# One pass over the gMLP's v weights per tile in place of two, in an eight-core transformer trunk

**Trace summary.** How to read it: one execution, slowest core, us unless ns; L and a number is a source line. 1 busy time by engine, 2 the same in 40 slices (tenths; PEclk the granted TensorE clock), 3 DMA queues, 4 the chain that set the end, 5 groups by cost and what they waited for, 6 DMA issues and landing times.

```text
span 7066.7 us, 86934 instructions; the slowest of 8 cores (6932.8 to 7066.7 us)
## 1 busy us (share of the span) xinstructions
PE 5691.2 (81%) x32564; PEld 2655.7 (38%) x32564; DVE 2569.9 (36%) x3510; ACT 2024.9 (29%) x3109; POOL 685.5 (10%) x743
## 2 busy tenths in 40 slices
PE   4887465779999845557999999577899997678996
PEld 2333122334444312223444444254344443444442
DVE  0232323333344223224244142545242343654233
ACT  1211222322223112223212232365132221554212
POOL 1010000110111000001110100101111110001000
PEclk9999677889999967778999999788899998888887
DMA  8666577866655557777655554655666655455543
GB/s 132 93 89 89 84 113 107 108 78 77 80 74 73 79 87 100 110 103 108 84 70 99 86 76 62 115 138 119 90 92 84 79 69 71 108 130 92 69 62 72
DMA packets 893411, 645.08 MB, mean 91 GB/s; under 512 B 36324, under 2 KB 867812, under 8 KB 892744
## 3 DMA queue, kind: packets, MB, share of 16 engines
q0 software_dynamic: 872400, 611.94, 60.4%
q1 hardware_dynamic: 20600, 27.58, 1.2%
HBM read 1161.15 MB, written 16.78 MB: 167 GB/s over the span
## 4 chain that ended last, share of the span: by engine, by line
PE 68%; DMA 19%; DVE 5%; ACT 4%; issue 3%; POOL 0%; DVEq 0%; POOLq 0%; SPq 0%; ACTq 0%
PE ps L426 32%; PE ps L447 17%; DMA wslot<-w_ada 10%; PE ps L611 3%; PE ps L519 2%; DMA g_L<-onesb 2%; DMA wslot<-ffn_gu 2%; PE ps L536 2%; DMA wslot<-KT_scr 2%; PE ps L756 2%; ACT N L340 2%; PE ps L716 1%; DMA wslot<-gmlp_w_in 1%; DVE a_rinv L791 1%; PE ps L810 1%
## 5 line engine op out<-in xcount | busy, mean ns | idle before, releaser
L426 PE MATMUL ps<-hT,wslot 128*128 128x512 bf16 x11264 | 2516.3, 387 | 31.9 <-ACT hT L332 15.9
L426 PEld LDWEIGHTS ps<-hT,wslot 128*128 128x128 bf16 x11264 | 1119.2, 99 | 1427.1 <-issue 228.8
L447 PE MATMUL ps<-hid,wslot 128*128 128x512 bf16 x5632 | 1256.1, 387 | 0.0
L436 DVE TENSOR_TENSOR hid<-ps,sg 128x512 bf16<-128x512 f32 x704 | 453.2, 686 | 1741.1 <-PE ps L426 1695.2
L434 ACT ACTIVATE sg<-ps 128x512 f32<-128x512 f32 x704 | 385.8, 595 | 1982.1 <-PE ps L426 1848.0
L447 PEld LDWEIGHTS ps<-hid,wslot 128*128 128x128 bf16 x5632 | 559.6, 99 | 692.4 <-issue 114.6
L121 POOL DMA_DIRECT2D wslot<-ffn_gu x352 | 307.7, 874 | 2537.5 <-DMA wslot<-ffn_gu 1141.7
L348 DVE SCALAR_TENSOR_TENSOR N<-ps,coef,N 128x512 f32<-128x512 f32 x384 | 287.7, 749 | 711.4 <-PE ps L447 514.0
L357 ACT ACTIVATE sq<-N 128x512 f32<-128x512 f32 x336 | 211.8, 630 | 1157.5 <-DVE N L348 1157.5
L287 PE MATMUL ps<-cact,wslot 128*128 128x1 bf16 x2432 | 74.2, 164 | 494.5 <-DMA wslot<-w_ada 461.1
L536 PE MATMUL ps<-wslot,hT 128*128 128x512 bf16 x1024 | 302.4, 449 | 124.8 <-ACT g_vpre L543 91.4
(11 more groups left out here) (109 smaller groups left out, 3810.3 us busy)
## 6 DMA issues: line engine op xcount, KB each, us to landing
wslot<-ffn_gu POOLq DMA_DIRECT2D x352, 512.0 KB, 6.1
wslot<-gmlp_w_in POOLq DMA_DIRECT2D x96, 1024.0 KB, 12.5
wslot<-ffn_down POOLq DMA_DIRECT2D x64, 1408.0 KB, 12.0
wslot<-w_ada POOLq DMA_DIRECT2D x72, 1024.0 KB, 14.0
wslot<-gmlp_w_out POOLq DMA_DIRECT2D x32, 1024.0 KB, 11.3
wslot<-KT_scr POOLq DMA_DIRECT2D x24, 1280.0 KB, 8.2
wslot<-V_scr POOLq DMA_DIRECT2D x24, 1280.0 KB, 8.3
wslot<-attn_w_q POOLq DMA_DIRECT2D x16, 1024.0 KB, 9.8
```

Source lines behind the costliest of these rows:

```text
L426: k.op(k.pe, lambda pb=pb, kt=kt, li=li, coff=coff: nc.tensor.matmul(pb[:], view[:, kt, coff:coff + 128], hT[:, kt, li * TT:(li + 1) * TT] ...
L436: k.op(k.dve, lambda pu=pu, ti=ti, fc=fc, li=li: nc.vector.tensor_tensor(out=hid[:, fc, li * TT:(li + 1) * TT], in0=pu[:], in1=sg[ti][:], ...
L447: k.op(k.pe, lambda pb=pb, fc=fc, li=li, di=di: nc.tensor.matmul(pb[:], view[:, fc, di * 128:(di + 1) * 128], hid[:, fc, li * TT:(li + 1) ...
```

**Old kernel.**

| what | us |
|---|---|
| time, median of 2 runs | 7157.03 (6998.25 and 7315.81) |
| the profiled execution's own time | 7067.78 |
| its span, slowest core (the cores: 6932.8 to 7066.7) | 7066.7 |
| TensorE matmul busy | 5691.2 (81%) |
| VectorE busy | 2569.9 (36%) |
| ScalarE busy | 2024.9 (29%) |
| DMA queue of the weights, share of 16 engines | 60.4% |

**Task.**

```python
for l in range(DEPTH):                       # DEPTH = 4, N_A = 2, N_MOD = 9
    mod = (c_act @ w_ada[l] + b_ada[l]).reshape(B, 1, N_MOD, D)
    shift, scl, gate = ...                   # slices of mod
    h = x * (1.0 + scl[0]) + shift[0]
    y = swiglu(h, ffn_gu[l, 0], ffn_down[l, 0])
    x = layer_norm(ALPHA * x + 0.5 * gate[0] * y, ln_g[l, 0], ln_b[l, 0])
    h = x * (1.0 + scl[1]) + shift[1]
    if l < N_A:
        y = gmlp_mixer(h, ...)
    else:
        y = chunk_band_attention(h, ...)     # against one shared K/V made after layer N_A - 1
    x = layer_norm(ALPHA * x + gate[1] * y, ln_g[l, 1], ln_b[l, 1])
    h = x * (1.0 + scl[2]) + shift[2]
    y = swiglu(h, ffn_gu[l, 1], ffn_down[l, 1])
    x = layer_norm(ALPHA * x + 0.5 * gate[2] * y, ln_g[l, 2], ln_b[l, 2])

def gmlp_mixer(h, w_in, b_in, ln_g, ln_b, w_s, b_s, w_out):
    z = gelu(h @ w_in + b_in)                # h is 2048 x 1024, w_in is 1024 x 4096
    u, v = split(z, 2)                       # 2048 columns each
    v = layer_norm(v, ln_g, ln_b)
    v = v.reshape(B, S // 128, 128, 8, 256)  # windows of 128 positions
    s = einsum('gts,bnsgc->bntgc', w_s * mask, v) + b_s
    return (u * s) @ w_out
```

**Patch.** The gMLP goes over the v weights once per tile: for each loaded piece it computes all four windows. A tile then has 12 loads, and the normalization of windows 2 and 3 moves to behind the spatial products of windows 0 and 1. To hold four windows, g_vpre doubles (16 KB more per partition); to make room, the mean and the shift of LayerNorm are written over its sums, and the two buffers of silu live only in the feed-forward. LayerNorm's two matmuls are now issued in one step instead of two.

```diff
@@ LayerNorm, ln_finish @@
+        mean_t, nmr_t = s1[si], s2[si]
+
         def c1():
             p1, r1 = bank()
+            p2, r2 = bank()
             k.op(k.pe, lambda: nc.tensor.matmul(p1[:], ones32[:], s1[si][:], start=True, stop=True),
                  reads=[st_res[si], const_res], writes=[r1])
...
-        def c2():
-            p2, r2 = bank()
             k.op(k.pe, lambda: nc.tensor.matmul(p2[:], ones32[:], s2[si][:], start=True, stop=True),
                  reads=[st_res[si], const_res], writes=[r2])
...
+        def c2():
+            pass
@@ ffn @@
-        with nc.sbuf_tensor(f"hid{ci}", [128, NFC, 2 * TT], BF16) as hid:
+        with nc.sbuf_tensor(f"hid{ci}", [128, NFC, 2 * TT], BF16) as hid, \
+                nc.sbuf_tensor(f"sg{ci}", [128, NTMP, TT], F32) as sgt:
@@ gmlp @@
-            vpre = gsb("g_vpre", [128, 2, GH])
-            vpre_res = [[Res(fen) for _ in range(4)] for _ in range(2)]
+            vpre = gsb("g_vpre", [128, 4, GH])
+            vpre_res = [[Res(fen) for _ in range(4)] for _ in range(4)]
...
-                def vphase(wg):
+                def vphase():
                     for vc in range(4):
                         view, vres = wload((NDT, 512), [(0, NDT, 0, 512, w_in[:, :, GH + vc * 512:GH + (vc + 1) * 512])])
-                        for wi in range(2):
-                            w = wg * 2 + wi
+                        for w in range(4):
                             pb, pr = bank()
...
-                def chain_a(wi):
-                    sm = smal[:, wi, :]
+                def chain_a(w):
+                    wi = w % 2
+                    sm = smal[:, w, :]
...
-                vphase(0)
+                vphase()
                 chain_a(0)
                 chain_a(1)
                 uphase()
-                vphase(1)
                 yield
                 spatial(0, 0)
+                chain_a(2)
                 spatial(1, 1)
-                chain_a(0)
+                chain_a(3)
                 spatial(0, 2)
-                chain_a(1)
                 spatial(1, 3)
```

More of the change, by code:

```diff
@@ L173, in build_program @@
     NTMP = 2
-    sg = [sb(f"sg{i}", [128, TT]) for i in range(NTMP)]
-    sg_res = [Res() for _ in range(NTMP)]
     sq = [sb(f"sq{i}", [128, TT]) for i in range(2)]
@@ L180, in build_program @@
     st_res = [Res() for _ in range(2)]
-    mean_t = sb("mean_t", [128, TT])
     rstd_t = sb("rstd_t", [128, TT])
-    nmr_t = sb("nmr_t", [128, TT])
     stat_res = Res()
@@ L365, in ln_finish @@
         V = nc.vector
+        mean_t, nmr_t = s1[si], s2[si]
         def c1():
             p1, r1 = bank()
+            p2, r2 = bank()
             k.op(k.pe, lambda: nc.tensor.matmul(p1[:], ones32[:], s1[si][:], start=True, stop=True),
                  reads=[st_res[si], const_res], writes=[r1])
[L371 to L374, removed]
-        def c2():
-            p2, r2 = bank()
             k.op(k.pe, lambda: nc.tensor.matmul(p2[:], ones32[:], s2[si][:], start=True, stop=True),
                  reads=[st_res[si], const_res], writes=[r2])
+            k.op(k.dve, lambda: V.tensor_scalar(out=mean_t[:], in0=p1[:], scalar1=1.0 / D, scalar2=None, op0=ALU.mult),
+                 reads=[r1], writes=[st_res[si]])
+            k.op(k.act, lambda: nc.scalar.activation(out=nmr_t[:], in_=mean_t[:], func=AF.Square),
+                 reads=[st_res[si]], writes=[st_res[si]])
             k.op(k.dve, lambda: V.scalar_tensor_tensor(out=rstd_t[:], in0=p2[:], scalar=1.0 / D, in1=nmr_t[:],
                                                        op0=ALU.mult, op1=ALU.subtract),
-                 reads=[r2, stat_res], writes=[stat_res])
+                 reads=[r2, st_res[si]], writes=[stat_res])
+        def c2():
+            pass
         def c3():
@@ L394, in c4 @@
                                                        op0=ALU.mult, op1=ALU.mult),
-                 reads=[stat_res], writes=[stat_res])
+                 reads=[stat_res, st_res[si]], writes=[st_res[si]])
         def cn(dt):
@@ L401, in cn @@
             k.op(k.dve, lambda: V.tensor_tensor(out=nsl, in0=nsl, in1=nmr_t[:], op=ALU.add),
-                 reads=[stat_res], writes=[Nres[dt][gt]])
+                 reads=[st_res[si]], writes=[Nres[dt][gt]])
         deferred.extend([c1, c2, c3, c4] + [(lambda dt=dt: cn(dt)) for dt in range(NDT)])
@@ L409, in ffn @@
         fen = k.fence()
-        with nc.sbuf_tensor(f"hid{ci}", [128, NFC, 2 * TT], BF16) as hid:
+        with nc.sbuf_tensor(f"hid{ci}", [128, NFC, 2 * TT], BF16) as hid, \
+                nc.sbuf_tensor(f"sg{ci}", [128, NTMP, TT], F32) as sgt:
             hid_res = [[Res(fen) for _ in range(2)] for _ in range(NFC)]
+            sg = [sgt[:, i, :] for i in range(NTMP)]
+            sg_res = [Res(fen) for _ in range(NTMP)]
             for half in range(2):
@@ L433, in ffn @@
                             pu, ru = bu[li]
-                            k.op(k.act, lambda pg=pg, ti=ti: nc.scalar.activation(out=sg[ti][:], in_=pg[:], func=AF.Silu),
+                            k.op(k.act, lambda pg=pg, ti=ti: nc.scalar.activation(out=sg[ti], in_=pg[:], func=AF.Silu),
                                  reads=[rg], writes=[sg_res[ti]])
                             k.op(k.dve, lambda pu=pu, ti=ti, fc=fc, li=li: nc.vector.tensor_tensor(
-                                out=hid[:, fc, li * TT:(li + 1) * TT], in0=pu[:], in1=sg[ti][:], op=ALU.mult),
+                                out=hid[:, fc, li * TT:(li + 1) * TT], in0=pu[:], in1=sg[ti], op=ALU.mult),
                                 reads=[ru, sg_res[ti]], writes=[hid_res[fc][li]])
@@ L471, in gmlp @@
             Rr = gsb("g_R", [128, 1024], BF16)
-            smal = gsb("g_small", [128, 2, 4 * 6 + 2 + 2])
-            smal_res = [Res(fen) for _ in range(2)]
+            smal = gsb("g_small", [128, 4, 4 * 6 + 2 + 2])
+            smal_res = [Res(fen) for _ in range(4)]
             gbc_res, ws_res, L_res, R_res, r64_res, rtmp_res = (Res(fen) for _ in range(6))
@@ L542, in vphase @@
                                 reads=[r64_res, const_res], writes=[pr])
-                            k.op(k.act, lambda pb=pb, wi=wi, vc=vc: nc.scalar.activation(
-                                out=vpre[:, wi, vc * 512:(vc + 1) * 512], in_=pb[:], func=AF.Gelu),
-                                reads=[pr], writes=[vpre_res[wi][vc]])
-                def chain_a(wi):
-                    sm = smal[:, wi, :]
+                            k.op(k.act, lambda pb=pb, w=w, vc=vc: nc.scalar.activation(
+                                out=vpre[:, w, vc * 512:(vc + 1) * 512], in_=pb[:], func=AF.Gelu),
+                                reads=[pr], writes=[vpre_res[w][vc]])
@@ L549, in chain_a @@
+                def chain_a(w):
+                    wi = w % 2
+                    sm = smal[:, w, :]
                     for vc in range(4):
                         k.op(k.dve, lambda vc=vc: V.bn_stats(
-                            out=sm[:, vc * 6:(vc + 1) * 6], in_=vpre[:, wi, vc * 512:(vc + 1) * 512]),
-                            reads=[vpre_res[wi][vc]], writes=[smal_res[wi]])
+                            out=sm[:, vc * 6:(vc + 1) * 6], in_=vpre[:, w, vc * 512:(vc + 1) * 512]),
+                            reads=[vpre_res[w][vc]], writes=[smal_res[w]])
@@ L553, in chain_a @@
                     k.op(k.dve, lambda: V.bn_aggr(out=sm[:, 24:26], in_=sm[:, 0:24]),
-                         reads=[smal_res[wi]], writes=[smal_res[wi]])
+                         reads=[smal_res[w]], writes=[smal_res[w]])
                     k.op(k.dve, lambda: V.tensor_scalar(out=sm[:, 26:27], in0=sm[:, 25:26], scalar1=EPS, scalar2=None,
                                                         op0=ALU.add),
-                         reads=[smal_res[wi]], writes=[smal_res[wi]])
+                         reads=[smal_res[w]], writes=[smal_res[w]])
@@ L563, in chain_a @@
                                                                in1=sm[:, 26:27], op0=ALU.mult, op1=ALU.mult),
-                         reads=[smal_res[wi]], writes=[smal_res[wi]])
+                         reads=[smal_res[w]], writes=[smal_res[w]])
                     k.op(k.act, lambda: nc.scalar.activation(
-                        out=vpre[:, wi, :], in_=vpre[:, wi, :], func=AF.Identity, scale=sm[:, 26:27], bias=sm[:, 27:28]),
-                        reads=[smal_res[wi]], writes=vpre_res[wi])
@@ L568, in chain_a @@
-                    k.op(k.dve, lambda: V.tensor_tensor(out=vb[:, wi, :], in0=vpre[:, wi, :], in1=gbc[:], op=ALU.mult),
-                         reads=vpre_res[wi] + [gbc_res], writes=[vb_res[wi]])
+                        out=vpre[:, w, :], in_=vpre[:, w, :], func=AF.Identity, scale=sm[:, 26:27], bias=sm[:, 27:28]),
+                        reads=[smal_res[w]], writes=vpre_res[w])
+                    k.op(k.dve, lambda: V.tensor_tensor(out=vb[:, wi, :], in0=vpre[:, w, :], in1=gbc[:], op=ALU.mult),
+                         reads=vpre_res[w] + [gbc_res], writes=[vb_res[wi]])
```

**Outcome.** The edit saved 3.2% of the run time.

| what | before | after |
|---|---|---|
| time, median of all runs (us) | 7195.93 (10 runs, 6998.25 to 7430.39) | 6802.09 (11 runs, 6788.68 to 7597.36) |
| the profiled execution's own time (us) | 7067.78 | 6796.02 |
| its span, slowest core; the cores (us) | 7066.7; 6932.8 to 7066.7 | 6795.0; 6743.4 to 6795.0 |

The ratio after to before is 0.9676, 95% interval 0.9622 to 0.973: faster by 3.2%. By the lowest times, 6998.25 and 6788.68 us, it is 3.0%. In some executions of either program one die or both run at a lower granted clock, which is why the medians of all runs can lie far above the lowest; the ratio leaves those out.

The account below looks back on a forecast made before the run. The three weight slots, not TensorE, bound the two gMLP mixers. Savings of 82 and 75 us sum to 157 us, giving 6911 or 6841 us from 7067.78 or 6998.25 us; forecast 6890 us, range 6810 to 7020 us.

Parts of the forecast that it names:

- the slots and not the transfers were the limit: gMLP mixers: w_ada loads issue only once a slot frees, so TensorE stands 12 to 18 us on two transfers.
- the number of hooks stays and only moves: gMLPs: six hooks a tile instead of eight; the second's last tile, 158.6 us, becomes a 190 us tile.
- The exposed work of the two added windows: gMLP tile with hooks: each v period left exposes two more groups, 5.3 us each, 10.6 us in all.
- The moved normalization: gMLP windows 2 and 3: stays behind the same ScalarE work, so counted as nothing.
- LayerNorm's joined matmuls and the buffers: LayerNorm: joining its matmuls neither adds nor removes any, counted as nothing; the prediction gives the buffers no term.
- The sum by terms: Both gMLPs: 82 us saved in the second, 75 us in the first, 157 us together.
- the two periods that go: gMLP tile with hooks: two of its eight periods are removed, 48.3 us.
- The strongest way to the other side: gMLP tiles with hooks stay at 228 us, extra 1.8 tiles cost 69 us each, about 7190 us; slower had 0.04.

**Why the prediction was right, and where its sum fell short.**

**The outcome and its cause.** I forecast 6890 us, 157 us less, with 0.58 for faster by over 2%. The time was 6802.09 us, ratio 0.9676, just below the range of 6810 to 7020 us. The main cause is the one named: the second pass over the v weights is gone, and with it, in each tile, four slot turns whose transfers TensorE stood waiting for. The change took 189.9 us out of the two gMLPs; with that pass alone put back into the changed kernel 168.3 us of them came back, and the lowest time of the whole kernel was 6961.56 us, where the kernel before had 6984.35 us on the same chip.

**That the slots and not the transfers were the limit** was right. The w_ada load of a hook gets its slot only when the piece ahead has been used up. Giving the w_ada loads a slot of their own, with every byte and matmul of before kept, took the tile from 228.7 to 196 us and raised its DMA share from 0.78 to 0.94; a period with v pieces on both sides went from 24.0 to 20.2 us, at 160 in place of 133 GB/s. Cutting the second pass to an eighth of its bytes but keeping its slot turns gave 82.8 us, half of the 168.3. The bytes are not without weight, then: the removed periods were the ones nearest to the limit of the transfers, with a DMA share of 0.94 in the one read from the chain. The Trainium skill, "DMA: Bandwidth & Descriptors", section "Rules for kernel authors", says to issue a transfer early, compute, and wait on its semaphore late; by that rule a hook whose load is waited on by the very next matmuls is the fault to look for, and the trace agrees with 461.1 us of waits for w_ada before and 345.5 us after. The reason given there is the fixed setup cost; here nearly the whole transfer is exposed.

**That the number of hooks stays and only moves** was right, and it kept the forecast from being far too high. The tiles with hooks gained 44 us each, but in the second gMLP the last tile, free of hooks before, went from 162.3 to 188.8 us. Eight tiles at 44 us would have been about 355 us; the gMLPs gave 190 us. What I counted wrong is that a hook is not always a load: the last one of each set only adds a bias. In the first gMLP the 18 loads end with the third tile, so the last one is free of them (148.9 us, where I had 148 us for such a tile but put a fifth of a tile with hooks into it), and in the second the last tile makes five loads, not six. That it took 188.8 us where I had 190 us is partly luck: one load too many stood beside windows priced too high.

**The exposed work of the two added windows was sized too high.** I charged each of the two v periods left in a tile with 5.3 us, the two matmul groups as they stood in the chain, 3.44 + 1.85 us, and so got 190 us for the tile. It measured 184.4 us. Of the terms that I had given a price, this was the furthest off. Over all cores (medians), a period with v pieces on both sides went from 24.0 to 27.8 us (+3.8 us) and the one from v to u from 25.7 to 27.0 us (+1.3 us): 5.1 us a tile, where I had 10.6 us. Two things are in it. The first group behind the wait runs at the low clock level of 1.2 GHz (granted clock 0.51, 3.44 us for eight matmuls, after 12.9 us in which TensorE idled and 1 us of the narrow matmuls), and the next at 2.4 GHz (granted clock 1.00, 1.85 us); a piece pays for that first group once, however many windows follow it. I had taken the slow group into the price of the added ones, which run fast. The tile's mean granted clock rose from 0.74 to 0.80, and the v matmuls fell from 449 to 410 ns. The Trainium skill, "TensorE: Matmul & The Clock Gate", section "Part 1: The HAM clock gate", says that the array runs at half rate when idle and at full rate once busy; the 3.44 and 1.85 us agree. The other is that within the wait for w_ada the matmuls of the other piece of the pair go on: with four windows they cover more of it. TensorE's last idle time in the period fell from 12.2 to 7.0 us. Both fit what a w_ada load cost, 8.7 us before and 6.7 us after, and that 82.6 us of the gain are missing when the w_ada loads are left out; no run separates the two. The +1.3 us of the v-to-u period is smaller than its added matmuls; which of its transfers became shorter I did not isolate.

**The moved normalization was counted as nothing; it and the other small edits gave 21.6 us.** That is what remained of the gain with the second pass put back. I reasoned that it stays behind the same ScalarE work, the prologue of the next tile. That is so for its first step, but the statistics of window 3 were issued behind the spatial products of window 2, and so behind everything that those wait for; they now come behind those of window 1. TensorE's wait for the normalized v fell from 208.4 to 187.1 us, and already to 185.8 us in the kernel that had the second pass put back. That these 20 us and the 21.6 us are the same is argued from their size and place, not tested alone. In the second gMLP, from the end of the next tile's modulate and prescale on ScalarE to the first w_out matmul the chain took 25.4 us before (2894.82 to 2920.23) and 22.5 us after (2890.02 to 2912.55, in its third tile).

**LayerNorm's joined matmuls and the buffers** were counted as nothing, rightly: the feed-forward halves, where they are used most, take 153.7 and 77.7 us in both kernels.

**The sum by terms.** I had 82 us for the second gMLP and 75 us for the first; they gave 93.9 and 96.1 us, 33 us more in all. In a tile with hooks the two periods that go were worth 50.1 us by the medians of the traces (26.1 us for the one from u to v, 24.0 us for the one from v to v), where I had taken twice the latter, 48.3 us; and 5.1 us came back, where I had 10.6 us. The small edits gave their 21.6 us. Against these stands a term that I had left out: the period that crosses the spatial products now starts with a u piece in the place of a two-window v piece. It took 50.6 us with the second pass put back and 54.2 us in the changed kernel, 3.6 us a tile. The time itself came out below my range because the gain was larger than 157 us and because I had set the forecast between the lowest time before, 6998.25 us, and the profiled one, 7067.78 us; in the latter the slowest core had lost 72.6 us in its last four stages, where the granted clock was down to 0.81. The 189.9 us are 2.7% of 6998.25 us. The lowest times differ by 3.0% and the ratio gives 3.2%; the part beyond the gMLPs is not traced to a stage.

**The strongest way to the other side,** that a tile with hooks would keep its 228 us because the wait for w_ada grows by what the removed periods gave, did not come: that wait shrank, from 461.1 to 345.5 us.

**What to carry to other kernels.**

When two streams of weights share a ring of slots, read a period of the ring from the chain of waits, and count two things in it: the matmuls that stand before the slot is freed, and the transfers that start only then. Doing more work per loaded piece pays by the turns that go and, as it seems here, by the cover it gives to the other stream's wait: two more windows made a period 3.8 us longer and TensorE's idle time in it 5.2 us shorter. And where side work is handed out per load, removing loads does not remove it but spreads it on; a stage that was free of it will pay. Read the DMA share period by period: the mean of 0.78 here hid periods of 0.94 and of 0.39.

**What was not expected of the hardware.**

The granted clock of a stretch of dense matmuls is not a constant of the kernel. The gate/up stage of two tiles typically takes 153.7 us at a granted clock of 1.00, with all eight cores at work, but cores 6 and 7 of the profile before took 186.9 us for their last one, the same matmuls at 0.81:

```profile
6789.00:6976.00 187.00, 187.00 (x714) 77.48 (x713) 40.91 (x61) 22.19 (x39) 14.10 (x14) 0.81 0.47 59
```

That is 21.6% more time (186.9 / 153.7), close to 1 / 0.81. TensorE was busy without a gap in that window, so it was no idling that lowered it. Nor did it come to a whole die: cores 4 and 5 took 153.7 us for the same stage. In the profile with the second pass put back it was cores 2 and 3 that took 186.9 us for it, with 153.7 us on cores 0 and 1. Only the comparison by stage and core keeps such a stretch out of the account of a change.
